# Own tokens loaded and squared first, and the sequences of all engines remade, in a hybrid GLA and sliding-window layer on eight cores

## The chip, the cores and the metric

The kernel runs on all 8 cores of one Trainium2 chip. Every core computes 256 of the 2048 tokens, and no core talks to another. The metric is the device time of the slowest core, in microseconds (us).

## The reference

One layer, all in float32, cut to what matters here:

```python
h = rms_norm(x, norm1_w)
z = h @ w_in                    # split in g_q g_k g_v g_r g_low s_q s_k s_v
o_gla = gla_mixer(...)          # 4 heads, gated linear attention over all earlier tokens
o_swa = swa_sink_mixer(...)     # 8 heads, window of 128, rotary, sinks
x = x + concat(o_gla, o_swa) @ w_out
x = x + conv_ffn(rms_norm(x, norm2_w))   # up, width-3 conv, silu gate, down
return rms_norm(x, final_norm_w)
```

## The kernel before, in words

A float32 product is made of three single-pass products: each operand is split into a rounded part (`_hi`, made by ScalarE) and a rest (`_lo`, made by VectorE), and TensorE does hi·hi, hi·lo and lo·hi. So each piece of weights or tokens goes from a DMA over ScalarE and VectorE to TensorE.

The work has two halves. The second (output projection, feed-forward, final norm) is written out in loops and is not touched. The first is two kinds of work woven together:

- **Own steps**, for the core's own 256 tokens with 128 before them (KEYS = 384 columns). The tokens x_own come in two halves of 4 feature blocks, `own0` and `own1`. ScalarE squares them (`square0`, `square1`, L1003) and scales and rounds them (`h0`, `h1`, L1012, which also need `params`). VectorE makes the rests (`h_lo0`, `h_lo1`, L1342). TensorE sums the squares (`rstd`, L614, which needs `consts` as well), VectorE makes the mean square (L1300), ScalarE the logarithm and exponential (L997, L998), and VectorE three steps of `newton` (L1231 to L1233). After `rstd`, TensorE projects with the streamed weight chunks `w_0`, `w_1`, ...: `sk`, `sv`, `sq0` and so on (L547 to L549). `rope` (L1326 to L1337) makes the angles on VectorE, `sine` their sine and cosine on ScalarE, and `rope_sk`, `rope_sq0`, ... apply them.
- **Prefix steps**, for 14 tiles of 128 earlier tokens: `cols_i` and `rows_i` split the tile in two layouts, `Ka_i` and `Kb_i` project it with the weights `wkl0` to `wkl3`, `lowT_i`, `pre_i`, `ghi_i`, `glo_i` and `cum_i` make the decays, and `KXa_i` to `KXd_i` add the tile to the state sums in PSUM.

The order is written by hand in the table `ORDER`, one list for each engine: `sp` and `loads` are the DMAs issued by SyncE and by GpSimd, and `pe`, `act` and `dve` are the steps of TensorE, ScalarE and VectorE. Each engine runs its list strictly in order; waits on semaphores stand inside the steps. Own steps of TensorE take the two banks of `own_ps` in turn, by their place in the list `pe` alone, so a step waits until the step two places before it has been read out. A weight slot (4 in this half) is loaded again once the projection that read it is done, which the DMA queue of SyncE waits for. A load listed behind such a wait is issued behind it.

The count of instructions, and what each step does, don't depend on the table. The lines that decide the opening:

```python
elif item in ("square0", "square1"):
    act.wait_ge(sem(f"xo_load{half}"), 16)
elif item in ("h0", "h1"):
    act.wait_ge(sem(f"xo_load{half}"), 16)
    act.wait_ge(sem("param_load"), 16)
elif item == "rstd":                      # TensorE
    pe.wait_ge(sem("const_load"), 16)
    ...  pe.wait_ge(sem("xo_sq"), 2 * k // KD + 1)
elif item in PROJ:                        # TensorE, for each of 8 blocks k
    pe.wait_ge(sem("h_lo"), 2 * k // KD + 1)
```

Of the kernel before, what the change touches and what calls it, by code (L numbers as in the profile page):

```python
# [119 lines left out]

ORDER = {
    "sp": """
        wkl0 own0 w_0 own1 w_1 w_2 wkl1 wlow w_3 wkl2 window wkl3 w_4 w_5 w_6 masks w_7
# [4 lines left out]
    "pe": """
        rstd sk sv sq0 rope_sk Ka_0 Kb_0 svT2 rope_sq0 Ka_1 lowT_0 sq1 pre_0 Kb_1 rope_sq1 sq2 lowT_1 cum_0 low
        rope_sq2 pre_1 KXb_0 KXc_0 KXa_0 KXd_0 Ka_2 sq3 cum_1 Kb_2 rope_sq3 KXc_1 KXa_1 score1_0 KXb_1 lowT_2 KXd_1  # L130
        k0 pre_2 Ka_3 Kb_3 k1 cum_2 lowT_3 q1 pre_3 KXb_2 KXa_2 KXc_2 KXd_2 q0 cum_3 score0 Ka_4 svT0 Kb_4 KXb_3
        KXa_3 lowT_4 KXc_3 pre_4 KXd_3 Ka_5 Kb_5 cum_4 v0 v1 KXc_4 lowT_5 KXb_4 score1_1 KXa_4 pre_5 KXd_4 gk Ka_6
        Kb_6 v2 rcol cum_5 v3 KXb_5 KXc_5 lowT_6 KXa_5 svT1 pre_6 KXd_5 vA r0 Ka_7 Kb_7 cum_6 r1 KXa_6 lowT_7 KXc_6
        pre_7 KXb_6 KXd_6 vB r2 Ka_8 cum_7 Kb_8 r3 lowT_8 KXc_7 turn0 pre_8 KXa_7 KXb_7 pv0 KXd_7 turn11 cum_8 Ka_9
        Kb_9 KXc_8 KXb_8 turn10 KXa_8 KXd_8 lowT_9 pre_9 span0 Ka_10 Kb_10 cum_9 pv1 lowT_10 KXc_9 pre_10 KXa_9
        KXb_9 score2_0 KXd_9 Ka_11 cum_10 score2_1 Kb_11 KXc_10 span1 KXb_10 lowT_11 KXa_10 pre_11 span2 KXd_10
        Ka_12 span3 cum_11 Kb_12 span4 KXa_11 KXb_11 KXc_11 lowT_12 turn20 KXd_11 pre_12 vC Ka_13 span5 Kb_13
        turn21 cum_12 lowT_13 span6 pre_13 KXa_12 KXb_12 span7 KXc_12 cum_13 KXd_12 span8 KXb_13 KXa_13 KXc_13
        KXd_13 pv2 S0 S1 intra0 intra1
    """.split(),  # L140
    "act": """
        h0 w2 wkl0 square0 w_0 square1 h1 cols_0 w_1 cols_1 w_2 sine rstd sk rows_0 wkl1 wkl2 sq0 wkl3 w_3 w_4 Kb_0
        svT2 rows_1 lowT_0 sq1 pre_0 w_5 ghi_0 gate_w Kb_1 cols_2 sq2 w_6 cum_0 lowT_1 pre_1 w_7 ghi_1 sq3 cum_1
        rows_2 lowb cols_3 Kb_2 w_8 w_9 lowT_2 pre_2 ghi_2 rows_3 Kb_3 w_10 cols_4 lowT_3 cum_2 w_11 pre_3 ghi_3
        cum_3 rows_4 Kb_4 cols_5 lowT_4 pre_4 svT0 ghi_4 w_12 cum_4 rows_5 w_13 cols_6 v0 exp0 Kb_5 v1 w_14 lowT_5
        pre_5 gk ghi_5 w_15 rows_6 v2 cum_5 Kb_6 rcol exp1 cols_7 v3 lowT_6 svT1 w_16 pre_6 vA ghi_6 w_17 rows_7
        cum_6 Kb_7 lowT_7 pre_7 cols_8 vB ghi_7 w_18 w_19 rows_8 cum_7 Kb_8 cols_9 diff lowT_8 turn0 pre_8 levels0
        ghi_8 pv0 levels1 cum_8 turn11 w_20 rows_9 Kb_9 turn10 lowT_9 cols_10 pre_9 ghi_9 rows_10 cols_11 cum_9
        Kb_10 levels2 lowT_10 pv1 pre_10 levels3 ghi_10 silu cum_10 w_21 rows_11 Kb_11 cols_12 lowT_11 pre_11
        ghi_11 exp2 cum_11 rows_12 cols_13 Kb_12 lowT_12 turn20 pre_12 vC ghi_12 rows_13 Kb_13 turn21 cum_12  # L150
        lowT_13 pre_13 ghi_13 cum_13 sums pv2 w_22 w_23 S0 S1 w_24
    """.split(),
    "dve": """
        tables h_lo0 w_0 rope h_lo1 rstd w_1 cols_0 w_2 cols_1 newton sv wkl0 wkl1 sine wkl2 wkl3 rope_sk w_3 Kb_0
        rows_0 w_4 rope_sq0 pre_0 rope_sq1 glo_0 Kb_1 gate_w cum_0 cols_2 w_5 rope_sq2 low pre_1 w_6 glo_1 rows_1
        cum_1 rope_sq3 Kb_2 score1_0 w_7 cols_3 q_first rows_2 w_8 pre_2 glo_2 w_9 Kb_3 k0 cum_2 w_10 k1 pre_3 w_11
        glo_3 q1 cols_4 rows_3 q0 cum_3 lowb rows_4 Kb_4 cols_5 score0 pre_4 glo_4 cum_4 w_12 rows_5 Kb_5 cols_6
        w_13 score1_1 pre_5 norm0 gk glo_5 cum_5 Kb_6 w_14 cols_7 rows_6 pre_6 w_15 glo_6 w_16 cum_6 rows_7 Kb_7 r0
        r1 w_17 norm1 pre_7 cols_8 glo_7 w_18 cum_7 rows_8 Kb_8 r2 cols_9 r3 levels0 pre_8 levels1 glo_8 cum_8 mult
        Kb_9 times0 levels2 cols_10 pre_9 rows_9 glo_9 span0 times1 cum_9 Kb_10 cols_11 levels3 rows_10 pre_10  # L160
        score2_0 glo_10 times2 cum_10 score2_1 Kb_11 span1 cols_12 w_19 pre_11 span2 glo_11 rows_11 span3 cum_11
        norm2 Kb_12 span4 rows_12 cols_13 w_20 pre_12 times3 span5 glo_12 rows_13 Kb_13 cum_12 span6 pre_13 glo_13
        span7 cum_13 span8 w_21 sums w_22 w_23 w_24
# [1653 lines left out]
```

## Time and profile before

| | |
|---|---|
| median of 3 runs | 460.62 us (460.17 to 462.5) |
| the profiled execution | 461.03 us |
| its span, core 3, the slowest | 459.2 us |
| spans of the eight cores | 450.7 to 459.2 us |
| busy on core 3 | TensorE 428.6 us, VectorE 347.1 us, ScalarE 281.9 us, GpSimd 54.0 us |
| TensorE's first matmul, core 3 | 15.14 us |

The span runs from the first to the last instruction of a core. The time of the execution is 1.8 us more than the longest span. In what follows PE is TensorE, PEld its weight loads, DVE is VectorE, ACT is ScalarE, POOL is GpSimd and SPq the queue of SyncE. Matmuls overlap in the profile, so their starts, not their durations, tell the rate.

### The profile page before, as it was taken

To read this page: it belongs to the slowest core of one execution; us is meant where nothing else is said; L and a number is where in the kernel's file an instruction comes from. 1 tells how busy PE (TensorE), PEld (TensorE's weight loads), DVE (VectorE), ACT (ScalarE), POOL (GpSimd) and SP (SyncE) were. 2 spreads that over 40 slices of the span, in tenths; PEclk is the share of its full clock that TensorE was granted. 3 is DMA by queue.
4 is the path that set the end of the run, shared out by engine and by line. 5 is a ranking of instruction groups with operands and counts; after the bars stand their busy time and mean duration, and the time that the engine had idled before them with its cause. 6 is when DMAs were issued, how large, how long until landed. Compare 5 with 4: busy or idle time off the path is not lost.

```text
span 459.2 us, 8214 instructions; the slowest of 8 cores (450.7 to 459.2 us)
## 1 busy us (share of the span) xinstructions
PE 428.6 (93%) x3146; PEld 396.2 (86%) x3146; DVE 347.1 (76%) x636; ACT 281.9 (61%) x505; POOL 54.0 (12%) x91
## 2 busy tenths in 40 slices
...
GB/s 220 325 224 166 85 140 181 174 153 138 154 150 153 142 42 93 93 48 0 225 233 143 270 140 183 185 184 183 184 184 183 184 183 186 184 183 185 46 0 91
DMA packets 20006, 71.44 MB, mean 156 GB/s; under 512 B 2275, under 2 KB 2419, under 8 KB 19968
## 3 DMA queue, kind: packets, MB, share of 16 engines
...
q10 hardware_dynamic: 144, 0.26, 0.2%
...
## 4 chain that ended last, share of the span: by engine, by line
PE 70%; DVE 11%; DMA 7%; ACT 7%; issue 4%; POOL 1%; SPq 0%; DVEq 0%; ACTq 0%; POOLq 0%
PE kx_ps L547 7%; PE kx_ps L549 7%; PE kx_ps L548 7%; PE own_ps L547 7%; PE own_ps L549 7%; PE own_ps L548 7%; PE a_ps L547 4%; PE a_ps L548 4%; PE a_ps L549 4%; PE r_ps L549 3%; PE r_ps L547 3%; PE r_ps L548 3%; DMA x_rows_raw<-in_x_rows 3%; DMA consts<-in_consts 2%; DMA w_raw<-in_stream 2%
## 5 line engine op out<-in xcount | busy, mean ns | idle before, releaser
L1226 DVE TENSOR_TENSOR w_split<-w_raw,w_split 128x1024 fp32r<-128x1024 f32 x96 | 116.8, 1217 | 10.3 <-ACT w_split L923 9.9
L923 ACT ACTIVATE w_split<-w_raw 128x1024 fp32r<-128x1024 f32 x96 | 100.0, 1046 | 7.9 <-DMA w_raw<-in_stream 7.9
L547 PE MATMUL own_ps<-h_hi,w_split 128*128 128x258 f32 (+1 forms) x320 | 92.2, 288 | 0.2 <-DVE h_lo L1342 0.2
L549 PE MATMUL own_ps<-h_hi,w_split 128*128 128x258 f32 (+1 forms) x320 | 91.2, 285 | 0.0
L548 PE MATMUL own_ps<-h_lo,w_split 128*128 128x258 f32 (+1 forms) x320 | 91.2, 285 | 0.0
L547 PEld LDWEIGHTS own_ps<-h_hi,w_split 128*128 128x128 f32 x320 | 60.4, 189 | 1.4 <-DVE h_lo L1342 0.5
L548 PEld LDWEIGHTS own_ps<-h_lo,w_split 128*128 128x128 f32 x320 | 60.4, 189 | 0.6
L549 PEld LDWEIGHTS own_ps<-h_hi,w_split 128*128 128x128 f32 x320 | 60.2, 188 | 0.0
L1171 ACT ACTIVATE conv_gate<-gate_scaled,params 128x256 f32<-128x256 f32 x22 | 13.2, 602 | 37.4 <-DVE gate_scaled L1621 37.4
L547 PE MATMUL kx_ps<-kd_hi,x_rows_hi 128*128 128x256 f32 x112 | 34.2, 306 | 1.4 <-DVE kd_lo L1293 1.4
L547 PE MATMUL kx_ps<-w_split,gated_hi 128*128 128x512 f32 x88 | 34.7, 395 | 0.5 <-DVE gated_lo L1654 0.5
L548 PE MATMUL kx_ps<-w_split,gated_hi 128*128 128x512 f32 x88 | 34.8, 395 | 0.0
L549 PE MATMUL kx_ps<-w_split,gated_lo 128*128 128x512 f32 x88 | 34.8, 395 | 0.0
L548 PE MATMUL kx_ps<-kd_lo,x_rows_hi 128*128 128x256 f32 x112 | 32.0, 286 | 0.0
L549 PE MATMUL kx_ps<-kd_hi,x_rows_lo 128*128 128x256 f32 x112 | 32.0, 286 | 0.0
L1175 ACT ACTIVATE conv_up<-up_scaled,params 128x256 f32<-128x256 f32 x22 | 13.3, 602 | 28.8 <-DVE up_scaled L1621 28.7
L547 PE MATMUL a_ps<-h_hi,w_split 128*128 128x258 f32 x88 | 25.3, 288 | 0.0
L548 PE MATMUL a_ps<-h_lo,w_split 128*128 128x258 f32 x88 | 25.0, 284 | 0.0
L549 PE MATMUL a_ps<-h_hi,w_split 128*128 128x258 f32 x88 | 24.9, 283 | 0.0
L549 PE MATMUL r_ps<-h_hi,w_split 128*128 128x258 f32 x88 | 24.9, 283 | 0.0
L547 PE MATMUL r_ps<-h_hi,w_split 128*128 128x258 f32 x88 | 24.9, 283 | 0.0
L548 PE MATMUL r_ps<-h_lo,w_split 128*128 128x258 f32 x88 | 24.9, 282 | 0.0
...
## 6 DMA issues: line engine op xcount, KB each, us to landing
...
x_own<-in_x_own SPq DMA_DIRECT2D x2, 768.0 KB, 9.8
...
```

The costliest lines, as they stand in the source:

```text
L547: pe.matmul(dst, lhs[0], rhs[0], start=first, stop=False, skip_group_check=check)
L548: pe.matmul(dst, lhs[0], rhs[1], start=False, stop=False, skip_group_check=check)
L549: return pe.matmul(dst, lhs[1], rhs[0], start=False, stop=last, skip_group_check=check)
L923: act.activation(w_parts[slot(n)][0], w_raws[slot(n)][:], ACT.Copy).then_inc(sem("w_hi"), 1)
L1171: act.activation(cg[u][:], zg[u][:, 2:MIX], ACT.Identity, scale=cw[:, 2, c:c + 1], bias=cb[:, c:c + 1]).then_inc(sem("gate_tap"), 1)
L1175: act.activation(cu[u][:], zu[u][:, 2:MIX], ACT.Identity, scale=cw[:, 2, NF + c:NF + c + 1], bias=cb[:, NF + c:NF + c + 1]).then_inc(sem(" ...
L1226: dve.tensor_tensor(lo, w_raws[slot(n)][:], hi.bitcast(F32), ALU.subtract).then_inc(sem("w_lo"), 1)
```

## The change

Only the table `ORDER` changes. The same steps stand in it, in another order. The two lists of loads are, in full:

```diff
     "sp": """
-        wkl0 own0 w_0 own1 w_1 w_2 wkl1 wlow w_3 wkl2 window wkl3 w_4 w_5 w_6 masks w_7
+        own0 w_0 own1 w_1 w_2 wkl0 wkl1 wkl2 w_3 wkl3 w_4 w_5 wlow window w_6 masks w_7
     """.split(),
     "loads": """
-        params consts w2 pos cols0b cols0a cols1 rows1 rows0
+        params w2 consts pos cols0a cols1 cols0b rows1 rows0
     """.split(),
```

The beginnings of the three lists of steps:

```diff
     "pe": """
-        rstd sk sv sq0 rope_sk Ka_0 Kb_0 svT2 rope_sq0 Ka_1 lowT_0 sq1 pre_0 Kb_1 rope_sq1 sq2 lowT_1 cum_0 low
+        rstd sk sv sq0 rope_sk Ka_0 rope_sq0 Kb_0 Ka_1 Kb_1 lowT_0 sq1 pre_0 lowT_1 rope_sq1 sq2 pre_1 cum_0 low
...
     "act": """
-        h0 w2 wkl0 square0 w_0 square1 h1 cols_0 w_1 cols_1 w_2 sine rstd sk rows_0 wkl1 wkl2 sq0 wkl3 w_3 w_4 Kb_0
+        square0 h0 w2 w_0 square1 h1 w_1 sine rstd w_2 wkl0 sk wkl1 cols_0 cols_1 wkl2 wkl3 w_3 sq0 w_4 rows_0 Kb_0
+        gate_w rows_1 Kb_1 lowT_0 w_5 cols_2 sq1 pre_0 w_6 ghi_0 lowT_1 cum_0 pre_1 sq2 ghi_1 lowb w_7 cum_1 sq3
...
     "dve": """
-        tables h_lo0 w_0 rope h_lo1 rstd w_1 cols_0 w_2 cols_1 newton sv wkl0 wkl1 sine wkl2 wkl3 rope_sk w_3 Kb_0
-        rows_0 w_4 rope_sq0 pre_0 rope_sq1 glo_0 Kb_1 gate_w cum_0 cols_2 w_5 rope_sq2 low pre_1 w_6 glo_1 rows_1
+        h_lo0 tables w_0 rope h_lo1 rstd w_1 newton wkl0 w_2 wkl1 cols_0 sine sv wkl2 wkl3 cols_1 rope_sk w_3
+        rows_0 Kb_0 w_4 gate_w w_5 Kb_1 rope_sq0 pre_0 rope_sq1 glo_0 cum_0 pre_1 glo_1 rope_sq2 low cols_2 rows_1
```

The remaining lines of the three lists, up to the last tile, are permuted in the same manner, mostly by a few places. Of the weight chunks, w_19 and w_20 are split later on VectorE (behind tile 12 and tile 13, where they stood at tiles 10 and 12), and vC and rcol are done earlier.

The first instructions of ScalarE, from its first table load; before:

```order
L1120 ACT_TABLE_LOAD
L1012 ACTIVATE h_hi<-x_own,params 128x384 x4
L1132 ACTIVATE w_aug<-w_raw 128x256
L1128 ACTIVATE wkl_hi<-wkl_raw,params 128x272 x2
L1003 ACTIVATE x_own_square<-x_own 128x1536
L923 ACTIVATE w_split<-w_raw_65 128x1024
L1003 ACTIVATE x_own_square<-x_own 128x1536
L1012 ACTIVATE h_hi<-x_own,params 128x384 x4
L936 ACTIVATE x_cols_hi<-x_cols_raw 128x512 x2
L923 ACTIVATE w_split<-w_raw_66 128x1024
L939 ACTIVATE x_cols_hi<-x_cols_raw 128x1024
L923 ACTIVATE w_split<-w_raw_67 128x1024
```

and now (w_raw_65 is chunk w_0, 66 is w_1, 67 is w_2, 68 is w_3):

```order
L1120 ACT_TABLE_LOAD
L1003 ACTIVATE x_own_square<-x_own 128x1536
L1012 ACTIVATE h_hi<-x_own,params 128x384 x4
L1132 ACTIVATE w_aug<-w_raw 128x256
L923 ACTIVATE w_split<-w_raw_65 128x1024
L1003 ACTIVATE x_own_square<-x_own 128x1536
L1012 ACTIVATE h_hi<-x_own,params 128x384 x4
L923 ACTIVATE w_split<-w_raw_66 128x1024
L1016 ACT_TABLE_LOAD
L1016 ACTIVATE sin<-sin 128x384
```

The first square stands at the head; the splits of x_cols and of w_2 have left the place ahead of the table load for the sine.

VectorE behind the mean square of the own tokens, as a piece of the difference:

```order
 L1300 TENSOR_SCALAR mean_square<-own_ps 128x384
 L1226 TENSOR_TENSOR w_split<-w_raw_66,w_split 128x1024
-L1245 TENSOR_TENSOR x_cols_lo<-x_cols_raw,x_cols_hi 128x512 x2
-L1226 TENSOR_TENSOR w_split<-w_raw_67,w_split 128x1024
-L1249 TENSOR_TENSOR x_cols_lo<-x_cols_raw,x_cols_hi 128x1024
 L1231 TENSOR_TENSOR newton<-rstd_own 128x384
 L1232 SCALAR_TENSOR_TENSOR newton<-newton,mean_square 128x384
 L1233 SCALAR_TENSOR_TENSOR rstd_own<-newton,rstd_own 128x384
+L1536 SCALAR_TENSOR_TENSOR wkl_lo<-wkl_raw,params,wkl_hi 128x272 x2
+L1226 TENSOR_TENSOR w_split<-w_raw_67,w_split 128x1024
+L1536 SCALAR_TENSOR_TENSOR wkl_lo<-wkl_raw,params,wkl_hi 128x272 x2
+L1245 TENSOR_TENSOR x_cols_lo<-x_cols_raw,x_cols_hi 128x512 x2
```

The three steps of newton have moved ahead of the splits of x_cols and of w_2.

VectorE some 12 us later, behind the rotary step of the keys (low_aug<-a_ps is the step Kb_0 of tile 0, low_aug<-r_ps is Kb_1 of tile 1):

```order
 L1226 TENSOR_TENSOR w_split<-w_raw_68,w_split 128x1024
-L1257 SCALAR_TENSOR_TENSOR low_aug<-a_ps,x_rstd,low_aug 128x16
-L1253 TENSOR_TENSOR x_rows_lo<-x_rows_raw,x_rows_hi 128x1024
-L1226 TENSOR_TENSOR w_split<-w_raw_65,w_split 128x1024
+L1253 TENSOR_TENSOR x_rows_lo<-x_rows_raw,x_rows_hi 128x1024
+L1257 SCALAR_TENSOR_TENSOR low_aug<-a_ps,x_rstd,low_aug 128x16
+L1226 TENSOR_TENSOR w_split<-w_raw_65,w_split 128x1024
+L1347 TENSOR_TENSOR w_low_lo<-w_low_raw,w_low_hi 128x400
+L1349 CAST level_masks<-masks_in 128x1024
+L1226 TENSOR_TENSOR w_split<-w_raw_66,w_split 128x1024
+L1257 SCALAR_TENSOR_TENSOR low_aug<-r_ps,x_rstd,low_aug 128x16
```

Kb_0 now stands behind the split of tile 0's rows, and Kb_1 ahead of the first rotary step of the queries, with the gate weights and two chunks between the two.

## Rows read from the trace of the kernel before

**Rows 1.** Spans and mean granted clock of two cores:

```profile
core 3: 459.2 us, clock 0.983
core 4: 450.7 us, clock 0.994
```

**Rows 2.** Core 3 by stretches: busy us of PE, PEld, DVE, ACT, POOL; granted clock; DMA:

```profile
25.00:30.00 5.00, 4.79 (x28) 4.63 (x27) 4.85 (x7) 4.91 (x9) 0.52 (x1) 1.00 0.76 254
...
41.00:60.00 19.00, 19.00 (x156) 18.89 (x157) 15.59 (x28) 9.71 (x21) 3.71 (x4) 1.00 0.36 115
...
100.00:140.00 40.00, 38.86 (x316) 37.38 (x315) 30.30 (x54) 30.73 (x72) 7.55 (x14) 1.00 0.47 160
140.00:180.00 40.00, 38.00 (x307) 33.95 (x306) 34.09 (x79) 33.08 (x59) 10.86 (x18) 0.96 0.29 105
180.00:215.00 35.00, 32.72 (x281) 29.89 (x280) 28.27 (x54) 19.37 (x50) 6.15 (x9) 0.90 0.13 46
```

**Rows 3.** TensorE of core 3 in order of time: start, us, line, tiles, idle before:

```profile
15.14 7.94 PE L614 MATMUL own_ps<-x_own_square,consts 128*128 128x384 f32 x16 [15.14 <-ACT x_own_square L1003]
...
25.37 0.44 PE L547 MATMUL own_ps<-h_hi,w_split 128*128 128x384 f32 x1 [0.21 <-DVE h_lo L1342]
...
40.94 0.33 PE L580 MATMUL a_ps<-consts,low_aug 128*128 128x128 f32 x1 [0.36 <-DVE low_aug L1257]
```

**Rows 4.** VectorE of core 3 in order of time:

```profile
11.79 0.63 DVE L1544 COPY head_rows<-consts 128x128 f32<-128x128 f32 x4 [2.14 <-DMA consts<-in_consts]
...
14.41 2.19 DVE L1342 SCALAR_TENSOR_TENSOR h_lo<-x_own,params,h_hi 128x384 fp32r<-128x384 f32 x4
16.52 1.21 DVE L1226 TENSOR_TENSOR w_split<-w_raw,w_split 128x1024 fp32r<-128x1024 f32 x1
...
23.12 2.20 DVE L1342 SCALAR_TENSOR_TENSOR h_lo<-x_own,params,h_hi 128x384 fp32r<-128x384 f32 x4
...
30.55 0.55 DVE L1231 TENSOR_TENSOR newton<-rstd_own 128x384 f32<-128x384 f32 x1
...
40.66 0.23 DVE L1257 SCALAR_TENSOR_TENSOR low_aug<-a_ps,x_rstd,low_aug 128x16 fp32r<-128x16 f32 x1
40.80 1.22 DVE L1253 TENSOR_TENSOR x_rows_lo<-x_rows_raw,x_rows_hi 128x1024 fp32r<-128x1024 f32 x1
```

**Rows 5.** ScalarE of core 3 in order of time:

```profile
9.54 2.13 ACT L1012 ACTIVATE h_hi<-x_own,params 128x384 fp32r<-128x384 f32 x4 [7.52 <-DMA params<-in_params]
12.38 0.42 ACT L1132 ACTIVATE w_aug<-w_raw 128x256 fp32r<-128x256 f32 x1 [0.71 <-DMA w_raw<-in_w]
...
15.85 1.47 ACT L1003 ACTIVATE x_own_square<-x_own 128x1536 f32<-128x1536 f32 x1
...
22.18 1.04 ACT L923 ACTIVATE w_split<-w_raw 128x1024 fp32r<-128x1024 f32 x1
23.23 1.28 ACT L1016 ACT_TABLE_LOAD   x1
24.53 0.53 ACT L1016 ACTIVATE sin<-sin 128x384 f32<-128x384 f32 x1
...
26.78 0.53 ACT L997 ACTIVATE rstd_own<-mean_square 128x384 f32<-128x384 f32 x1
```

**Rows 6.** DMAs issued in the first 1.5 us: KB, us from issue to landing:

```profile
x_own<-in_x_own SPq DMA_DIRECT2D x1, 768.0 KB, 7.1
...
params<-in_params POOLq DMA_DIRECT2D x1, 100.5 KB, 8.2
```

**Rows 7.** GpSimd behind the mean square of the rows of tile 0:

```profile
29.48 1.23 POOL L525 TENSOR_SCALAR x_eps<-x_ms 128x1 f32<-128x1 f32 x1 [23.10 <-ACT x_rows_hi L946]
```

**Rows 8.** Core 0: first TensorE alone (PE, clock, DMA), then all engines as in Rows 2:

```profile
24.00:26.00 2.00, 0.97 (x6) 1.00 0.99 312
...
165.00:170.00 5.00, 2.65 (x17) 1.40 (x14) 3.14 (x8) 4.16 (x7) 1.64 (x3) 0.97 0.00 0
170.00:175.00 5.00, 5.00 (x32) 4.55 (x32) 3.85 (x9) 4.42 (x7) 0.06 (x1) 0.69 0.00 0
```

More of the change, by code:

```diff
@@ L122 @@
     "sp": """
-        wkl0 own0 w_0 own1 w_1 w_2 wkl1 wlow w_3 wkl2 window wkl3 w_4 w_5 w_6 masks w_7
+        own0 w_0 own1 w_1 w_2 wkl0 wkl1 wkl2 w_3 wkl3 w_4 w_5 wlow window w_6 masks w_7
     """.split(),
     "loads": """
-        params consts w2 pos cols0b cols0a cols1 rows1 rows0
+        params w2 consts pos cols0a cols1 cols0b rows1 rows0
     """.split(),
     "pe": """
-        rstd sk sv sq0 rope_sk Ka_0 Kb_0 svT2 rope_sq0 Ka_1 lowT_0 sq1 pre_0 Kb_1 rope_sq1 sq2 lowT_1 cum_0 low
-        rope_sq2 pre_1 KXb_0 KXc_0 KXa_0 KXd_0 Ka_2 sq3 cum_1 Kb_2 rope_sq3 KXc_1 KXa_1 score1_0 KXb_1 lowT_2 KXd_1
@@ L131 @@
[L131 to L139, printed above, removed]
+        rstd sk sv sq0 rope_sk Ka_0 rope_sq0 Kb_0 Ka_1 Kb_1 lowT_0 sq1 pre_0 lowT_1 rope_sq1 sq2 pre_1 cum_0 low
+        rope_sq2 KXc_0 KXb_0 KXa_0 KXd_0 cum_1 sq3 Ka_2 KXa_1 rope_sq3 Kb_2 score1_0 lowT_2 KXc_1 KXb_1 svT2 KXd_1
@@ new lines @@
+        pre_2 k0 Ka_3 Kb_3 cum_2 k1 KXb_2 lowT_3 KXa_2 pre_3 KXc_2 KXd_2 q1 q0 Ka_4 cum_3 svT0 Kb_4 score0 rcol
+        KXc_3 KXb_3 lowT_4 KXa_3 KXd_3 pre_4 v1 v0 cum_4 Ka_5 Kb_5 score1_1 lowT_5 KXa_4 pre_5 KXb_4 KXc_4 gk KXd_4
+        Ka_6 Kb_6 v3 cum_5 v2 lowT_6 KXa_5 KXc_5 svT1 vA KXb_5 KXd_5 Ka_7 pre_6 Kb_7 r0 vB cum_6 r1 lowT_7 KXa_6
+        pre_7 KXb_6 KXc_6 KXd_6 Ka_8 Kb_8 turn0 cum_7 r2 r3 lowT_8 KXb_7 pre_8 pv0 KXc_7 KXa_7 KXd_7 cum_8 turn11
+        Ka_9 turn10 Kb_9 KXc_8 KXa_8 KXb_8 lowT_9 KXd_8 pre_9 span0 Ka_10 Kb_10 cum_9 pv1 lowT_10 KXb_9 KXc_9
@@ L140 @@
+        pre_10 KXa_9 score2_0 KXd_9 Ka_11 cum_10 score2_1 Kb_11 KXa_10 span1 KXc_10 lowT_11 pre_11 span2 KXb_10
+        KXd_10 vC cum_11 span3 Ka_12 KXc_11 Kb_12 KXa_11 turn20 KXb_11 lowT_12 KXd_11 span4 pre_12 Ka_13 span5
+        Kb_13 turn21 cum_12 lowT_13 span6 pre_13 KXc_12 KXb_12 span7 KXa_12 cum_13 KXd_12 span8 KXa_13 KXc_13
+        KXb_13 KXd_13 pv2 S0 S1 intra0 intra1
     """.split(),
     "act": """
-        h0 w2 wkl0 square0 w_0 square1 h1 cols_0 w_1 cols_1 w_2 sine rstd sk rows_0 wkl1 wkl2 sq0 wkl3 w_3 w_4 Kb_0
@@ L143 @@
[L143 to L151, printed above, removed]
+        square0 h0 w2 w_0 square1 h1 w_1 sine rstd w_2 wkl0 sk wkl1 cols_0 cols_1 wkl2 wkl3 w_3 sq0 w_4 rows_0 Kb_0
@@ new lines @@
+        gate_w rows_1 Kb_1 lowT_0 w_5 cols_2 sq1 pre_0 w_6 ghi_0 lowT_1 cum_0 pre_1 sq2 ghi_1 lowb w_7 cum_1 sq3
+        w_8 rows_2 Kb_2 cols_3 w_9 lowT_2 pre_2 ghi_2 svT2 rows_3 cum_2 Kb_3 cols_4 lowT_3 pre_3 w_10 w_11 ghi_3
+        rows_4 cum_3 svT0 Kb_4 lowT_4 cols_5 pre_4 w_12 rcol ghi_4 rows_5 cols_6 v1 cum_4 w_13 v0 Kb_5 exp0 lowT_5
+        pre_5 w_14 gk ghi_5 w_15 rows_6 cum_5 v3 Kb_6 cols_7 v2 exp1 lowT_6 w_16 vA svT1 pre_6 diff ghi_6 rows_7
+        cum_6 Kb_7 cols_8 lowT_7 w_17 pre_7 ghi_7 w_18 vB cum_7 turn0 rows_8 cols_9 Kb_8 lowT_8 pre_8 pv0 ghi_8
@@ L152 @@
+        levels0 cum_8 turn11 rows_9 Kb_9 turn10 lowT_9 cols_10 pre_9 w_19 levels1 ghi_9 rows_10 cum_9 Kb_10 levels2
+        silu pv1 lowT_10 cols_11 pre_10 ghi_10 cum_10 w_20 rows_11 Kb_11 cols_12 lowT_11 pre_11 ghi_11 vC cum_11
+        exp2 rows_12 Kb_12 cols_13 turn20 lowT_12 levels3 pre_12 ghi_12 rows_13 Kb_13 turn21 cum_12 lowT_13 pre_13
+        w_21 ghi_13 cum_13 sums pv2 w_22 S0 w_23 S1 w_24
     """.split(),
     "dve": """
-        tables h_lo0 w_0 rope h_lo1 rstd w_1 cols_0 w_2 cols_1 newton sv wkl0 wkl1 sine wkl2 wkl3 rope_sk w_3 Kb_0
@@ L155 @@
-        rows_0 w_4 rope_sq0 pre_0 rope_sq1 glo_0 Kb_1 gate_w cum_0 cols_2 w_5 rope_sq2 low pre_1 w_6 glo_1 rows_1
[L156 to L163, printed above, removed]
+        h_lo0 tables w_0 rope h_lo1 rstd w_1 newton wkl0 w_2 wkl1 cols_0 sine sv wkl2 wkl3 cols_1 rope_sk w_3
```

8 lines of the change are left out of this document (added).

## The prediction

> **What bounds the kernel now.** I read the cores first. Core 3 is the slowest by 8.5 us over core 4, and its mean clock is the lower one [rows 1]; the work of the cores is alike, so the slowest core is partly a matter of how often its clock fell. Then core 3 by stretches [rows 2]: once TensorE is under way it is the bound, with 4.79 of 5 us busy from 25 us and all 19 of 19 us from 41 us. Its idle time lies elsewhere: 15.14 us before its first matmul [rows 3], and 1.14, 2.00 and 2.28 us, together 5.4 us, in the three stretches from 100 to 215 us, where VectorE is busy 92.7 of 115 us. A gain must come out of these. Third, the opening in order of time. TensorE begins when ScalarE has squared own0, and ScalarE reaches that square late, behind h0, a wait for w2 that ends at 12.38 us, and wkl0 [rows 5]. That is what the change removes. But TensorE waits a second time, until 25.37 us, for h_lo1 [rows 3], and this one hangs on VectorE, which from 11.79 us works through tables, h_lo0, w_0, rope and h_lo1 with hardly a pause [rows 4].
>
> **The change part by part, on core 3.**
>
> *The first matmul.* own0 landed 7.1 us after its issue at 1.16 us (so at 8.3) with wkl0 ahead of it [rows 6]; now it is first in its queue. A square takes 1.47 us [rows 5], so the first is over by some 9.8 us, and TensorE waits for consts instead, which let VectorE start at 11.79 us [rows 4]; with w2 issued ahead of it I take 12.3. Gain at this point: 15.14 - 12.3 = 2.8 us. The 16 matmuls of squares took 7.5 us from the first to the start of sk; they would end near 19.8, sk's first half (12 matmuls, about 2.1 us by the starts behind 22.62) near 22.
>
> *The second wait.* VectorE now takes h_lo0 first. h0 can start at 9.54 us at the earliest (params, landed 8.2 us after issue [rows 6]) and takes 2.13 us [rows 5], so h_lo0 starts at 11.67, where the chain before started at 11.79 [rows 4]. Behind it stand the same items: tables (14.41 - 11.79 = 2.6 us), h_lo0 2.1, w_0 1.1, rope 5.5, h_lo1 2.2. The end of h_lo1 moves from 25.3 to 25.2. Of the 2.8 us, 0.1 is left; TensorE sits idle for about 3 us between 22 and 25 instead. **Term: -0.1 us.** Bounds: h0 cannot start before params; if w2 (waited for by tables) or own1 came 0.5 us later, +0.5; if params came at 8.5 us instead of 9.5, -1.0.
>
> *The sine.* The table load of 1.28 us began at 23.23, right behind the split of w_2 [rows 5]. Now only w_1 stands between h1 and it, so it lies in idle time, and by the waits written in the code it needs nothing of rope. The sine can start as rope ends, at 23.1. The second table load then ends about 25.4, before the mean square, so ln and exp follow that one directly: rst at 26.9 instead of 27.9, and newton can start at 27.0 behind w_1, where it started at 30.55 [rows 4]. TensorE did not wait for newton before (none of its waits names it), so this is worth nothing by itself; it pays for sv, whose read-out frees the bank that rope_sk wants. The row has the sine starting 0.02 us behind the load (23.23 + 1.28 against 24.53 [rows 5]), and the sum uses that. The Trainium skill (ScalarE: Activation LUTs, "What ACT_TABLE_LOAD costs") adds a drain of about 1.38 us to each switch; the trace does not show it, and by that page, as an estimate, rst would come some 1.2 us later and the sum would be worse by up to 1 us.
>
> *From 25 to 42 us.* VectorE's list from w_1 to Kb_0 holds what it held, with rows_0 (1.22 us) more in front of Kb_0. With no pause in it, Kb_0 ends at 40.9 - 0.1 + 1.2 = 42 us by the starts of [rows 4]. TensorE has Kb_1 (12 matmuls, 1.5 us by their starts) to put in between and less svT2 (0.2 us): its work from 25.2 ends at 41.4. On the way rope_sk waits about 0.15 us for sv. So it waits 0.5 us for lowT_0, against 0.36 before [rows 3].
>
> *From 42 to 50 us.* Here I see the cost. Kb_1 needs the row scale of tile 1: rows_1 ends on ScalarE near 42.6, its squares near 41.6, and GpSimd's first step alone took 1.23 us, the scale about 2 us [rows 7]; ScalarE then does Kb_1, lowT_0 and w_5 and is through w_5 at about 45.4. VectorE wants w_5 ahead of Kb_1, so Kb_1 ends near 46.7 and rope_sq0 frees its bank near 47.2. TensorE has only sq1 and pre_0 (3.0 us, to 45.0) in between. It waits 1.6 us for lowT_1 and 0.4 for rope_sq1, where all of 41 to 60 us was busy [rows 2]. Waits of the opening together: 0.15 + 0.5 + 1.6 + 0.4 = 2.7 against 0.36. **Term: +2.3 us**, an estimate from chained starts. Bounds: 0 (the chain on ScalarE runs 2 us ahead of this) and +4 (one more chunk late).
>
> *What is taken back.* Nothing makes up for lost TensorE time while it is fully busy. From 100 to 215 us it waits 5.4 us for others [rows 2]. Those that hang on VectorE's backlog or on a load swallow a delay; those inside a tile's own chain don't. I take half of the loss. **Term: -1.2 us**, bounds 0 and -2.3.
>
> *The rest of the sequences.* The same instructions, moved a few places. Two chunk splits (1.21 us each [rows 4]) leave VectorE's dense stretch from 140 to 200 us. Bounds: half of the 5.4 us of waits gone, or as much again added, 2.7 us either way. Nothing in the trace puts it nearer to one. **Term: 0.**
>
> *DMAs.* The bytes are the same, and the reloads behind w_4 wait for the same projections. wlow and window now stand behind the waits of w_4 and w_5, so they are issued near 32 us; their users come at 40 us and later.
>
> **Sum:** -0.1 + 2.3 - 1.2 + 0 = +1.0 us. On the profiled execution of 461.03 us that is 462.0; the median of the runs is 0.4 lower, so 461.6 us.
>
> **The rivals.**
>
> *R1, the remade lists pay.* The head start goes through as far as it can and the later waits shrink: 2.7 of the 5.4 us go, and the 1.6 us wait near 45 us does not appear because ScalarE keeps ahead. For it: the lists were made together, and newton comes 3.5 us earlier. Against it: h_lo1 does not move. Time: 460.6 - 0.1 - 2.7 = 457.8 us.
>
> *R2, slower, by the clock.* TensorE has worked for 10 us and then stands still about 3 us, from 22 to 25. On core 0, 5 us with TensorE busy for only 2.65 were followed by 5 us at a mean clock of 0.69, that is half clock (1.2 of 2.4 GHz) for some 3 us, with 1.5 to 1.7 us lost; a pause of 1.0 us in 24 to 26 us had no such effect [rows 8]. So it decides between a pause of 1 us and one of 2.4 us. If the clock falls as TensorE resumes, 1.7 us are added, and if nothing of the 2.3 us is taken back: 460.6 - 0.1 + 2.3 + 1.7 = 464.5 us. Against it: a core that starts TensorE later has a shorter pause. The Trainium skill (TensorE: Matmul & The Clock Gate, "What's actually happening") says the same in general: the half clock is the default and activity lifts it, so a pause can bring it back.
>
> *R3, nothing moves.* The first matmul is earlier, all else comes out as before, also if own0 or w2 land so late that the squares don't start early. Time: 460.6 us.
>
> **Chances.** Forecast 0.48, R1 0.24, R2 0.18, R3 0.10. A measurement tells a change from none at about 0.5%, or 2.3 us: 458.3 and 462.9. Faster is R1, 0.24. Slower is R2 and a small part of the forecast (its losses not taken back), 0.18 + 0.08 = 0.26. Within is the rest, 0.50. The range runs from R1's time to just above R2's, since the slowest of eight cores also scatters by one such fall of the clock: 457.6 to 464.8.
>
> **What would show it.** Right: TensorE's first matmul near 12.3 us; a wait of 2 to 4 us in it for h_lo, ending near 25.2; newton near 27; then a wait for low_aug (r_ps) of over 1 us near 45. Wrong: h_lo1 well before 24.5 us (params or VectorE were not the bound), or TensorE without a wait from 42 to 60 us, or a clock below 1 between 25 and 30 (R2), or the waits from 100 to 215 us far from 5.4 us (the rest of the lists was not neutral).

## The result, and the profile after

The changed kernel is **slower: 1.0103 times the time before, 95% interval 1.0062 to 1.0144**, from two executions, of 466.43 and 466.66 us, beside six of 459.68 to 462.5 us of the kernel before. A second measurement, e12, gave 1.013 (1.010 to 1.016; 465.5 to 467.18 us beside 459.15 to 462.08). The prediction said 461.6 us, most likely no measurable change, and a range up to 464.8; the time lies above it. In the four other executions of the change, the profiled one of 476.27 us among them, two or more cores were held at a lower clock for long (there cores 2 and 3, at 0.81 for most of the first 180 us), as happens to some executions of either kernel; such executions are left out of the ratios, and those two cores out of what follows.

The cores of the changed kernel (span, mean granted clock):

```profile
core 0: 455.8 us, clock 0.993
core 1: 459.0 us, clock 0.994
core 2: 469.2 us, clock 0.929
core 3: 474.4 us, clock 0.924
core 4: 464.2 us, clock 0.983
core 5: 457.4 us, clock 0.990
core 6: 458.7 us, clock 0.995
core 7: 463.0 us, clock 0.981
```

The opening comes first, TensorE of core 0 in order of time, which answers to [rows 3]:

```profile
12.27 7.42 PE L614 MATMUL own_ps<-x_own_square,consts 128*128 128x384 f32 x16 [12.27 <-DMA consts<-in_consts]
24.73 0.44 PE L547 MATMUL own_ps<-h_hi,w_split 128*128 128x384 f32 x1 [2.95 <-DVE h_lo L1342]
34.36 0.91 PE L644 MATMUL own_ps<-z_sk,consts 128*128 128x384 f32 x2 [0.24 <-DVE z_sv L1312]
45.85 0.33 PE L580 MATMUL r_ps<-consts,low_aug 128*128 128x128 f32 x1 [1.00 <-DVE low_aug L1257]
```

and VectorE of the same core, which answers to [rows 4]:

```profile
22.47 2.20 DVE L1342 SCALAR_TENSOR_TENSOR h_lo<-x_own,params,h_hi 128x384 fp32r<-128x384 f32 x4
26.43 0.55 DVE L1231 TENSOR_TENSOR newton<-rstd_own 128x384 f32<-128x384 f32 x1
...
45.57 0.23 DVE L1257 SCALAR_TENSOR_TENSOR low_aug<-r_ps,x_rstd,low_aug 128x16 fp32r<-128x16 f32 x1
```

The first matmul is early, TensorE stands for 2.95 us until h_lo1 is there, and then loses 1.24 us in two waits. Core 0 has the earliest first matmul of the eight cores (12.27 to 14.42 us; core 3 has it at 13.15 us), and on all of them TensorE goes on at 24.7 to 26.2 us. Little is lost here. Core 5 by stretches, with the columns of [rows 2]:

```profile
25.00:30.00 5.00, 5.00 (x30) 5.00 (x30) 4.63 (x8) 4.67 (x10) 0.00 (x0) 1.00 0.78 250
...
41.00:60.00 19.00, 17.94 (x146) 17.43 (x145) 15.65 (x31) 10.61 (x24) 4.09 (x5) 1.00 0.35 116
100.00:140.00 40.00, 38.09 (x306) 36.55 (x305) 28.80 (x55) 31.84 (x74) 9.22 (x15) 1.00 0.43 147
140.00:180.00 40.00, 35.59 (x274) 31.84 (x275) 32.23 (x72) 27.73 (x49) 9.60 (x15) 0.91 0.29 98
180.00:215.00 35.00, 33.34 (x311) 29.71 (x308) 30.82 (x61) 25.69 (x58) 7.88 (x12) 1.00 0.19 69
```

Core 5 of the kernel before, in two of these stretches:

```profile
100.00:140.00 40.00, 38.45 (x314) 37.17 (x314) 30.31 (x54) 30.21 (x70) 7.21 (x14) 1.00 0.46 157
140.00:180.00 40.00, 34.73 (x284) 30.62 (x283) 31.96 (x77) 31.82 (x56) 8.15 (x15) 1.00 0.30 108
```

From 140 to 180 us TensorE is idle for 4.41 us, and its clock is 0.91. On this core the kernel before was idle for even longer there, 5.27 us, but at full clock; in the mean over the cores the idle time grew (table below). TensorE of core 5 names its two long waits behind 60 us:

```profile
104.32 0.92 PE L722 MATMUL own_ps<-z_sk,z_sq 64*128 64x192 f32 x8 [1.36 <-ACT z_v L1024]
...
172.27 0.58 PE L584 MATMUL a_ps<-w_aug,low_augT 128*128 128x256 f32 x1 [3.04 <-ACT low_augT L964]
```

Both are waits for ScalarE. The long waits of the same core of the kernel before, in these places, were for VectorE:

```profile
103.84 0.33 PE L580 MATMUL r_ps<-consts,low_aug 128*128 128x128 f32 x1 [1.13 <-DVE low_aug L1257]
...
169.69 0.33 PE L580 MATMUL a_ps<-consts,low_aug 128*128 128x128 f32 x1 [1.97 <-DVE low_aug L1257]
179.68 0.39 PE L547 MATMUL kx_ps<-kd_hi,x_rows_hi 128*128 128x256 f32 x1 [1.12 <-DVE kd_lo L1293]
```

So the new waits come partly in place of old ones. What ScalarE does ahead of the second, on core 5:

```profile
166.71 1.05 ACT L1066 ACTIVATE k_q_levels<-k_q_levels 128x1024 f32<-128x1024 f32 x1
167.78 1.28 ACT L1109 ACT_TABLE_LOAD   x1
169.07 1.06 ACT L1109 ACTIVATE z_r<-z_r 128x1032 f32<-128x1032 f32 x1
170.15 1.28 ACT L1110 ACT_TABLE_LOAD   x1
171.45 0.60 ACT L1096 ACTIVATE swa_out<-own_ps 128x512 f32<-128x512 f32 x1
171.94 0.27 ACT L964 ACTIVATE low_augT<-a_ps 128x128 fp32r<-128x128 f32 x1
```

`silu` (the two table loads and the activation between them, 3.6 us) and `pv1` (swa_out) stand in the new list between `levels2` and `lowT_10`; in the old one `silu` stood behind `ghi_10`. TensorE needs the 0.27 us copy of low_augT at the end of that queue. And behind the wait the clock falls. Core 5 after, then the same stretch of core 5 of the kernel before:

```profile
170.00:175.00 5.00, 2.73 (x13) 2.51 (x15) 1.70 (x3) 4.42 (x9) 0.00 (x0) 0.64 0.00 0
175.00:180.00 5.00, 5.00 (x32) 4.42 (x30) 3.09 (x5) 0.68 (x2) 1.15 (x2) 0.68 0.20 53
```

```profile
170.00:175.00 5.00, 5.00 (x44) 4.64 (x43) 5.00 (x10) 4.39 (x8) 0.68 (x2) 1.00 0.00 0
175.00:180.00 5.00, 3.88 (x31) 3.29 (x30) 3.35 (x10) 4.96 (x6) 0.47 (x1) 1.00 0.60 213
```

0.64 and 0.68 are means over 5 us of full clock (2.4 GHz) and half clock (1.2 GHz); together they are 3.4 us of work at full clock that did not get done.

**All cores counted.** The table has, for each kernel of this study, the mean over the cores of its profiled execution (those held at 0.81 left out) of idle TensorE time in stretches, in us (length less busy); "clock" is the time lost to a lower clock between 12 and 442 us, the sum of length times (1 - clock) over 5 us stretches; and behind it how many cores had a stretch with a clock under 0.94 in 22 to 32, 102 to 112 and 167 to 182 us. The ratio is to the kernel before, timed on the same chip. The last column, called the mean core in what follows, is steadier than the slowest core: the mean span of the eight cores over the executions behind the ratio, less the same of the kernel before on that chip, with the number of executions; single executions of a kernel scatter in it by 0.4 to 1.2 us (standard deviation; 2.5 us in e3).

| kernel | ratio, interval | 12-60 | 60-100 | 100-140 | 140-182 | 182-215 | clock | at 22, 102, 167 us | mean core, us |
|---|---|---|---|---|---|---|---|---|---|
| before | 1 | 3.9 | 0.0 | 0.9 | 3.3 | 1.9 | 1.9 | 0, 0, 3 of 8 | 0 |
| the change | 1.0103 (1.0062-1.0144) | 4.7 | 0.0 | 2.1 | 4.1 | 2.3 | 3.7 | 1, 1, 6 of 6 | - |
| e12, the change again | 1.013 (1.010-1.016) | 4.7 | 0.0 | 1.9 | 4.2 | 2.5 | 5.3 | 4, 3, 8 of 8 | +5.3 (3) |
| e1 new opening only | 1.0007 (0.997-1.0043) | 4.8 | 0.2 | 0.6 | 3.4 | 2.2 | 2.8 | 4, 0, 2 of 8 | +1.0 (3) |
| e2 old opening, rest new | 1.0136 (1.0092-1.018) | 4.4 | 1.8 | 1.9 | 4.4 | 2.2 | 3.8 | 0, 3, 7 of 8 | +6.3 (3) |
| e3 silu back | 1.0108 (1.0041-1.0174) | 5.2 | 0.1 | 1.8 | 3.0 | 1.6 | 2.3 | 3, 2, 0 of 8 | +3.2 (3) |
| e4 v1, v0 first | 1.0145 (1.0106-1.0185) | 4.9 | 0.0 | 2.4 | 4.3 | 2.6 | 6.0 | 4, 6, 8 of 8 | +7.2 (2) |
| e5 before, silu forward | 1.008 (1.0053-1.0107) | 3.9 | 0.1 | 0.9 | 4.5 | 2.8 | 4.7 | 0, 0, 8 of 8 | +3.2 (5) |
| e6 silu, score1_1 back | 1.0228 (1.0188-1.0268) | 4.8 | 0.1 | 2.8 | 2.2 | 2.1 | 5.1 | 3, 5, 0 of 6 | - |
| e7 e1, h_lo1 early | 1.005 (1.0021-1.0079) | 5.3 | 0.2 | 0.7 | 3.1 | 2.2 | 3.4 | 6, 0, 2 of 8 | +2.5 (6) |
| e8 first piece alone | 1.0028 (1.0001-1.0056) | 4.0 | 0.1 | 0.7 | 2.9 | 2.1 | 3.4 | 5, 0, 3 of 8 | +1.0 (10) |
| e9 tile 5, silu back | 1.0048 (1.002-1.0075) | 4.6 | 1.3 | 0.5 | 3.1 | 1.6 | 2.8 | 1, 0, 1 of 8 | +2.4 (10) |
| e10 e1, tile 5 new | 1.0092 (1.0059-1.0125) | 4.7 | 0.1 | 2.2 | 2.7 | 2.4 | 2.8 | 1, 4, 2 of 8 | +3.4 (4) |
| e11 e10, silu forward | 1.0138 (1.0101-1.0176) | 4.8 | 0.2 | 2.3 | 4.9 | 2.7 | 4.7 | 1, 3, 8 of 8 | +6.5 (4) |

In the profiled execution alone the mean over the cores is 5.5 us longer than before (459.7 against 454.2). Over 12 to 380 us idle time rose by 3.0 us (15.0 against 12.0) and the time lost to the clock by 1.8 us; in e12 it is 6.7 us longer, 3.3 and 3.4. So the loss is waits and clock: 3.0 and 1.8 us in the one, about equal parts in the other.

### The profile page after: what moved, and what is told of

It is laid out like the page before. It is cut to its first block, busy times and chain, and to the rows that moved or that the text cites. A ratio compares the mean times of both kernels' runs of the same rounds, so it can differ in the third digit from the quotient of the medians.

```text
span 474.4 us, 8214 instructions; the slowest of 8 cores (455.8 to 474.4 us)
## 1 busy us (share of the span) xinstructions
PE 442.3 (93%) x3146; PEld 410.3 (86%) x3146; DVE 348.1 (73%) x636; ACT 282.0 (59%) x505; POOL 51.0 (11%) x91
## 4 chain that ended last, share of the span: by engine, by line
PE 79%; ACT 7%; DMA 6%; DVE 5%; issue 2%; POOL 1%; SPq 0%; DVEq 0%; ACTq 0%; POOLq 0%
PE own_ps L547 9%; PE own_ps L549 9%; PE own_ps L548 9%; PE kx_ps L547 8%; PE kx_ps L549 7%; PE kx_ps L548 7%; PE a_ps L547 4%; PE a_ps L548 4%; PE a_ps L549 4%; PE r_ps L547 4%; PE r_ps L548 4%; PE r_ps L549 4%; DMA x_rows_raw<-in_x_rows 2%; DMA params<-in_params 2%; DMA w_raw<-in_stream 1%
## 5 line engine op out<-in xcount | busy, mean ns | idle before, releaser
L547 PE MATMUL own_ps<-h_hi,w_split 128*128 128x258 f32 (+1 forms) x320 | 94.8, 296 | 2.9 <-DVE h_lo L1342 2.9
L549 PE MATMUL own_ps<-h_hi,w_split 128*128 128x258 f32 (+1 forms) x320 | 94.0, 294 | 0.0
L548 PE MATMUL own_ps<-h_lo,w_split 128*128 128x258 f32 (+1 forms) x320 | 94.0, 294 | 0.0
L547 PEld LDWEIGHTS own_ps<-h_hi,w_split 128*128 128x128 f32 x320 | 64.3, 201 | 3.9 <-DVE h_lo L1342 3.3
L548 PEld LDWEIGHTS own_ps<-h_lo,w_split 128*128 128x128 f32 x320 | 64.3, 201 | 0.6
L549 PEld LDWEIGHTS own_ps<-h_hi,w_split 128*128 128x128 f32 x320 | 64.1, 200 | 0.0
L547 PE MATMUL kx_ps<-kd_hi,x_rows_hi 128*128 128x256 f32 x112 | 36.5, 326 | 0.0
L548 PE MATMUL kx_ps<-kd_lo,x_rows_hi 128*128 128x256 f32 x112 | 34.0, 303 | 0.0
L549 PE MATMUL kx_ps<-kd_hi,x_rows_lo 128*128 128x256 f32 x112 | 34.0, 303 | 0.0
L547 PEld LDWEIGHTS kx_ps<-kd_hi,x_rows_hi 128*128 128x128 f32 x112 | 24.3, 217 | 1.3 <-issue 0.4
```

Of the source, the lines that this page charges most:

```text
L547: pe.matmul(dst, lhs[0], rhs[0], start=first, stop=False, skip_group_check=check)
L548: pe.matmul(dst, lhs[0], rhs[1], start=False, stop=False, skip_group_check=check)
L549: return pe.matmul(dst, lhs[1], rhs[0], start=False, stop=last, skip_group_check=check)
```

## The experiments

**e1 and e2: which part of the lists costs?** Both lists of an engine hold the same items up to a cut (42 on TensorE, 50 on ScalarE, 41 on VectorE, where tile 2 is in work), so they can be joined there. e1 has the new loads and openings and the old rest, e2 the reverse:

```diff
-    pe: before[:42] + before[42:]; act: before[:50] + before[50:]; dve: before[:41] + before[41:]
+e1  pe: change[:42] + before[42:]; act: change[:50] + before[50:]; dve: change[:41] + before[41:]; loads of the change
+e2  pe: before[:42] + change[42:]; act: before[:50] + change[50:]; dve: before[:41] + change[41:]; loads of before
```

> The loads and the opening of the change (TensorE up to its step cum_2, ScalarE up to ghi_2, VectorE up to score1_0), and behind that the lists of before. Theory A (the loss is in the opening: h_lo1 no earlier, and a wait near 45 us): the typical core, by the median span of a die with full clock, is 2 to 3 us longer than before, and most of the loss of the change is here. Theory B (the loss is behind tile 2, where ScalarE stands between TensorE and its next step): 0 to 1 us longer.

> The loads and the opening of before and behind that the lists of the change. Theory A: within 1 us of before. Theory B: 3 to 4 us longer than before on the typical core, with TensorE's waits for z_v near 100 us (1.3 to 2.5 us) and for low_augT near 170 us (1 to 3 us) still there.

e1 came out at 1.0007, e2 at 1.0136. The opening that the title speaks of costs nothing that the slowest core shows, and 1.0 us on the mean core (456.3 us against 455.3); the rest holds nearly all of the loss (and e2 has a wait of 1.78 us near 78 us that the change has not, from the joint). e1 also tells that nothing is taken back: its waits from 100 to 215 us sum to 6.2 us, as in the kernel before, although its opening waits 0.9 us more.

**e3: silu back.**

```diff
-        ... cum_9 Kb_10 levels2 silu pv1 lowT_10 cols_11 pre_10 ghi_10 cum_10 ...
+        ... cum_9 Kb_10 levels2 pv1 lowT_10 cols_11 pre_10 ghi_10 silu cum_10 ...
```

> The change, with the step silu on ScalarE (two table loads and one activation, 3.65 us) put back from ahead of lowT_10 to behind ghi_10. Theory B: the wait for low_augT near 172 us (1.1 to 3.0 us) goes, a wait of about 1 us for kd_lo of tile 10 comes in its place as before, and the typical core gets 1 to 2 us shorter than with the change. Theory A: no difference over 0.5 us.

The ratio, 1.0108, hardly tells it from the change, since its interval reaches from 1.0041 to 1.0174. The traces do. TensorE of core 1 has no wait at lowT_10 and its old wait for kd_lo back:

```profile
176.86 0.39 PE L547 MATMUL kx_ps<-kd_hi,x_rows_hi 128*128 128x256 f32 x1 [1.24 <-DVE kd_lo L1293]
```

Idle time of 140 to 182 us falls from 4.1 to 3.0 us, and no core of eight has a lower clock at 167 to 182 us, where all six had one in the change. The mean core takes 458.5 us, 3.2 us more than with the kernel before on this chip, where the change takes 5.3 us more (e12, on another chip). With e3's scatter of 2.5 us that only hints at a part of the loss, not all; e5 weighs it better.

**e4: the wait near 105 us, first try.** ScalarE's v1 and v0, whose z_v TensorE waits for, go ahead of the split of tile 5:

```diff
-        ... ghi_4 rows_5 cols_6 v1 cum_4 w_13 v0 Kb_5 ...
+        ... ghi_4 v1 v0 rows_5 cols_6 cum_4 w_13 Kb_5 ...
```

> The change, with v1 and v0 on ScalarE put ahead of rows_5 and cols_6, which wait for a load. Theory B: TensorE's wait for z_v near 104 us (1.3 to 2.5 us) goes and the typical core gets 1 to 2 us shorter than with the change, unless the same load is waited for a little later. Theory A: no difference over 0.5 us.

1.0145, no better. TensorE of core 5 shows why: the wait for z_v is gone, and another of 1.98 us stands at the next step.

```profile
106.22 0.33 PE L580 MATMUL r_ps<-consts,low_aug 128*128 128x128 f32 x1 [1.98 <-DVE low_aug L1257]
```

That step, lowT_5, needs the row scale of tile 5, so it needs rows_5, and ScalarE begins rows_5 when x_rows lands. In the change, on core 5:

```profile
99.31 1.06 ACT L946 ACTIVATE x_rows_hi<-x_rows_raw 128x1024 fp32r<-128x1024 f32 x1 [2.65 <-DMA x_rows_raw<-in_x_rows]
...
104.15 0.30 ACT L957 ACTIVATE low_aug<-r_ps,x_rstd 128x32 fp32r<-128x32 f32 x1
```

**e5: silu moved in the kernel before**, the converse of e3.

```diff
-        ... Kb_10 levels2 lowT_10 pv1 pre_10 levels3 ghi_10 silu cum_10 ...
+        ... Kb_10 levels2 silu lowT_10 pv1 pre_10 levels3 ghi_10 cum_10 ...
```

> The kernel before, with one item of ScalarE's list moved as the change moves it: silu stands behind levels2, ahead of lowT_10. Theory (two moved items make the waits, and a wait makes the clock fall behind it): TensorE waits about 3.0 us for low_augT near 172 us on most cores, in place of 1.1 us for kd_lo, and half the cores or more show a stretch of half clock within 5 us behind it (1.7 to 3.4 us each): 2.5 to 4.5 us longer, ratio 1.005 to 1.010. Rival (silu costs only where ScalarE is already late, which it is not in the kernel before): the wait stays under 1.5 us, and the time within 1 us of the kernel before.

1.008 (1.0053 to 1.0107), as the theory had it. On core 5 TensorE waits and the clock falls at once:

```profile
172.30 0.58 PE L584 MATMUL a_ps<-w_aug,low_augT 128*128 128x256 f32 x1 [2.65 <-ACT low_augT L964]
```

```profile
170.00:175.00 5.00, 2.70 (x12) 2.70 (x13) 2.58 (x6) 4.73 (x8) 0.00 (x0) 0.53 0.00 0
```

All eight cores have the lower clock there. One item moved in one list makes the mean core 3.2 us longer, more than half of what the change costs. Idle time from 100 to 215 us rose by only 2.0 us, but 2.8 us more went to the clock.

**e6: silu and score1_1 back.** On top of e3, TensorE does score1_1 behind lowT_5 and KXa_4.

```diff
-        ... v1 v0 cum_4 Ka_5 Kb_5 score1_1 lowT_5 KXa_4 pre_5 KXb_4 ...
+        ... v1 v0 cum_4 Ka_5 Kb_5 lowT_5 KXa_4 score1_1 pre_5 KXb_4 ...
```

> The changed kernel with two items back: silu behind ghi_10 on ScalarE, and score1_1 behind KXa_4 and lowT_5 on TensorE. Theory (score1_1 stands too early on TensorE for what ScalarE has done by then): the wait of 1.3 to 2.5 us near 104 to 107 us goes, and with it the half clock behind it; ratio to the kernel before 1.000 to 1.005. Rival (the wait belongs to ScalarE's lateness at tile 5, and only changes its place, as when v1 and v0 were moved): 100 to 140 us keeps 1.5 us or more of idle TensorE, and the ratio stays where silu alone brought it, at 1.007 to 1.011.

The ratio, 1.0228, can't be used: cores 0 and 1 were at 0.81 from about 110 to 260 us in the profiled execution, and had a mean clock of 0.926 to 0.932 in each of the six. The other six cores tell the place: 2.8 us of idle time from 100 to 140 us. As to this wait the rival holds: it only changes its place, as in e4.

**e7: h_lo1 early**, on top of e1.

```diff
-        h_lo0 tables w_0 rope h_lo1 rstd w_1 newton ...
+        h_lo0 tables w_0 h_lo1 rope rstd w_1 newton ...
```

> The new loads and the new opening with the rest of the kernel before, and VectorE makes h_lo1 behind w_0, ahead of rope. Theory (what the opening gains is taken back at the first low-rank tile): idle TensorE between 12 and 30 us falls by 2 us or more, newton comes 2 us later, and the wait for low_aug near 45 us grows by about as much; time within 1.5 us of the kernel before. Rival (the opening was held by h_lo1 alone): 2 to 3 us faster than the kernel before, ratio 0.994 to 0.996.

1.005, which is 2.3 us. Neither expectation held: the idle time from 12 to 30 us hardly fell (3.4 us against 3.7 of e1), newton came 1.4 us later, the wait for low_aug (now near 48 us) stayed at 1.0 us, and TensorE went on later, at 26.7 to 27.6 us on the eight cores where e1 has 24.8 to 26.4. Core 0:

```profile
26.72 0.58 PE L547 MATMUL own_ps<-h_hi,w_split 128*128 128x384 f32 x1 [2.82 <-issue]
```

sv needs the rest of w_1, and VectorE makes that behind rope and rstd, which h_lo1 now pushes back. So a wait for h_lo became one for the weights of the next step, which VectorE finished at 26.62 us (25.39 + 1.23):

```profile
24.70 0.55 DVE L1300 TENSOR_SCALAR mean_square<-own_ps 128x384 f32<-128x384 f32 x1
25.39 1.23 DVE L1226 TENSOR_TENSOR w_split<-w_raw,w_split 128x1024 fp32r<-128x1024 f32 x1
```

The opening is bound by VectorE's whole chain, not by the place of h_lo1 in it.

**e8: the title's change alone.** own0 is SyncE's first load and square0 ScalarE's first step; all else as before.

```diff
-sp:  wkl0 own0 w_0 ...        act: h0 w2 wkl0 square0 w_0 ...
+sp:  own0 wkl0 w_0 ...        act: square0 h0 w2 wkl0 w_0 ...
```

> The kernel before with only what the change's title says: own0 is SyncE's first load, and ScalarE's square0 stands ahead of h0; every other item stays. Theory (the first landing is not what bounds the run): the first matmul comes at the landing of consts, 12 to 14 us, the waits behind it for h_lo keep the end of the opening where it was; time within 1.5 us of the kernel before. Rival A: the earlier start is kept, 2 us faster. Rival B (weights wkl0 and h0 later): 2 us slower, by a wait between 25 and 60 us.

1.0028 (1.0001 to 1.0056), and 1.0 us more on the mean core: no gain from the earlier first matmul (12.74 us on core 3, against 15.14 [rows 3]). TensorE then waits 2.85 us for h_lo, until 26.31 us. The clock is lower at 22 to 32 us on five cores, and on none of the kernel before.

**e9: tile 5 in the old order, and silu back**, on top of e3. The old order has four steps between Kb_5 and lowT_5; the new has one, and that one itself waits for ScalarE.

```diff
-pe:  v1 v0 cum_4 Ka_5 Kb_5 score1_1 lowT_5 KXa_4 pre_5 KXb_4 KXc_4 gk KXd_4
+pe:  Ka_5 Kb_5 cum_4 v0 v1 KXc_4 lowT_5 KXb_4 score1_1 KXa_4 pre_5 KXd_4 gk
-act: rows_5 cols_6 v1 cum_4 w_13 v0 Kb_5 exp0 lowT_5 pre_5 w_14
+act: cum_4 rows_5 w_13 cols_6 v0 exp0 Kb_5 v1 w_14 lowT_5 pre_5
-dve: rows_5 cols_6 cum_4 Kb_5 score1_1 w_13
+dve: cum_4 rows_5 Kb_5 cols_6 w_13 score1_1
```

> The changed kernel with silu behind ghi_10 and with the order of tile 5 on TensorE, ScalarE and VectorE as the kernel before has it (v0, v1, cum_4 and KXc_4 stand between Kb_5 and lowT_5, score1_1 behind KXb_4). Theory (the wait near 105 us is there because nothing stands between Kb_5 and lowT_5 while ScalarE works off what x_rows let it begin): idle TensorE from 100 to 140 us falls to 0.4 to 1.2 us, the half clock behind it goes from most cores, and the ratio is 1.002 to 1.007. Rival (x_rows lands too late in the change whatever stands around it): idle stays over 1.5 us and the ratio at 1.008 or more.

1.0048 (1.002 to 1.0075), as expected. Core 0 from 100 to 140 us:

```profile
100.00:140.00 40.00, 39.27 (x319) 37.97 (x318) 27.89 (x50) 31.71 (x73) 9.40 (x15) 1.00 0.41 147
```

Idle there is 0.5 us in the mean, and no core's clock falls at 102 to 112 us. Part of it came back at another place: Kb_5 waits 1.0 us for x_cols_lo near 95 us, which stands in the table under 60 to 100.

**e10 and e11: the suspects put on the kernel before.** e10 is e1 with the three tile 5 lines above turned round; e11 has silu ahead of lowT_10 as well.

```diff
-e10 act:  ... Kb_10 levels2 lowT_10 pv1 pre_10 levels3 ghi_10 silu cum_10 ...
+e11 act:  ... Kb_10 levels2 silu lowT_10 pv1 pre_10 levels3 ghi_10 cum_10 ...
```

> The converse: new loads and opening, the rest of the kernel before, but tile 5 in the change's order on three engines. Theory: idle TensorE from 100 to 140 us grows from the 0.4 to 1.2 us of e1_new_opening to 1.5 to 3 us, half clock near 107 us on a third of the cores or more, 1.5 to 3 us longer than e1_new_opening, ratio to the kernel before 1.004 to 1.007. Rival (the wait near 105 us costs its length once and is taken back by later waits of 150 to 215 us): ratio as e1_new_opening, 1.001.

> e10_opening_tile5 with silu ahead of lowT_10 as well: the three suspected parts of the change put on the kernel before, all else as it was. Theory (these three are the change's cost): ratio to the kernel before as the change itself, 1.008 to 1.013, with half clock near 172 us on most cores. Rival (the other 100 moved items hold a good part of it): 1.004 to 1.007.

e10 came to 1.0092 (1.0059 to 1.0125), more than its theory's 1.004 to 1.007, with 2.2 us idle from 100 to 140 us. TensorE of its core 4:

```profile
105.48 1.36 PE L722 MATMUL own_ps<-z_sk,z_sq 64*128 64x192 f32 x8 [2.10 <-ACT z_v L1024]
```

e11 came to 1.0138 (1.0101 to 1.0176). On the mean core the three parts add up: the opening costs 1.0 us (e1), tile 5 brings it to 3.4 (e10), and silu to 6.5 (e11); silu's 3.1 us here agree with the 3.2 of e5.

**e12: the change once more**, beside these.

> The changed kernel itself once more, on the chip of the three runs beside it: ratio 1.008 to 1.014. Should it come out under 1.006, the loss that the other runs are held against was itself too large, and the parts are to be held against the new value.

1.013, and 5.3 us on the mean core. So e11, the kernel before with the new opening, one tile's order and silu moved, is as slow as the change with all of its moves, within the scatter of about 1 us.

## Why the prediction was wrong, step by step

- **The first matmul** (predicted 12.3 us): it waits for consts, as said, but comes at 12.27 us only on core 0; the eight cores have 12.27 to 14.42 us, and core 3, which the prediction was worked out for, 13.15. **The second wait** (about 3 us, until 25.2): 2.95 us, until 24.73, on core 0; 1.0 to 3.1 us, until 24.7 to 26.2, on the eight. The end is right, and so is the reading that the first landing is not the bound; e8 shows it alone. How late consts land changes only how the same time is split.
- **The sine** (newton at 27.0 us): 26.43 on core 0, 26.4 to 27.9 on the eight. Right. The Trainium skill (ScalarE: Activation LUTs, "What ACT_TABLE_LOAD costs") puts a drain on each switch; the trace does not agree, for behind the load at 167.78 us the activation starts at 169.07, which is 0.01 us after its 1.28 us.
- **From 25 to 42 us** (a wait of 0.5 us for lowT_0 and 0.15 for sv): on core 0 no wait for lowT_0, 0.24 us for sv. **From 42 to 50 us** (1.6 us for lowT_1, 0.4 for rope_sq1): 1.00 us for lowT_1 and none for rope_sq1, since low_aug is there at 45.57 us and not near 46.7. The step is right and its size was too large: the term of +2.3 us measures +0.9 us, 1.24 us of waits on core 0 against 0.36 [rows 3], and the same in the mean over the cores (1.2 against 0.3 us from 28 to 60 us).
- **What is taken back** (-1.2 us): nothing is. In e1 the later waits are as long as before.
- **The rest of the sequences (0, bounds 2.7 us either way): this step failed.** Waits from 100 to 215 us went from 6.2 to 8.6 us in the mean over the cores, +2.4 us. That is inside the bounds, but "the same instructions, moved a few places" was taken for neutral, and the middle of two bounds for an estimate. Two moves make the loss, as e3, e5, e9, e10 and e11 show: silu, 3.6 us with its two table loads, put in front of a copy that TensorE waits for (3.1 to 3.2 us on the mean core, with the clock); and at tile 5 v0 and v1 taken out from between Kb_5 and lowT_5, so that ScalarE's backlog behind the landing of x_rows lies open (2.4 us, e10 less e1). Both could have been suspected from the lists of the change and the durations of the kernel before.
- **The clock, the second part of the failure.** The sum had no term for it; R2 put one behind the pause of the opening alone. Its mechanism was right (a pause of 2 to 3 us, then 1.7 us lost), its place was too narrow. In the profiled execution the clock took 1.8 us more than before in the mean over the cores. With that, and with the measured waits (0.1 us less up to 30 us, 0.9 more from 28 to 60, 2.4 more from 100 to 215), the sum is -0.1 + 0.9 + 2.4 + 1.8 = 5.0 us, where the mean span of the same cores is 5.5 us longer. At 167 to 182 us, 45 of 46 cores of the six kernels with silu forward show the lower clock, and 13 of 62 of the eight others. At 102 to 112 us it is 27 of 60 where TensorE has tile 5 in the new order, and 0 of 48 where it has the old. Behind the opening pause it is 28 of 76 cores of the ten kernels with the new opening and 0 of 24 with the old. That an added wait brings on the lower clock is shown by e5 and e3, in both directions; which core is hit near 105 us and in the opening is not settled.
- **R1 and R3.** Later waits did not shrink, and more moved than nothing. R3 is, though, nearly what the opening alone does (e1: nothing on the slowest core, 1.0 us on the mean core).
- What stays open: e9, without both causes, is still 0.48% above the kernel before, 2.4 us on the mean core. The opening's 1.0 us (e1) and the new wait of 1.3 us between 60 and 100 us come to about that, but no run takes the latter out. e10 costs 2.4 us more than e1, where its added waits from 100 to 140 us are 1.6 us. No version of this study beat the kernel before.
